# A decoder step on one core: twelve modulation slots computed between the retention heads, a ten-slot weight ring in the second mixture layer, and state updates placed ahead of the norm's scaling

**Profile.** The page is one execution under the profiler, slowest core; times in us unless marked ns, Lnnn a source line. Parts: engine busy times, 40 slices in busy tenths (PEclk is TensorE's granted clock), DMA queues, the critical chain, the costliest instruction groups (busy, mean ns, idle before and its releaser), DMA issues.

```text
span 1363.1 us, 19520 instructions
## 1 busy us (share of the span) xinstructions
PE 1213.8 (89%) x6954; PEld 708.9 (52%) x6966; DVE 475.5 (35%) x1468; ACT 215.4 (16%) x434; POOL 137.2 (10%) x262
## 2 busy tenths in 40 slices
PE   6999986799998989999999999887788899999995
PEld 3786653378685443333445766653365443444343
DVE  1233444341002534444444211024312534444434
ACT  2001214332101310000002110023201310000001
POOL 3331111110001000000000023223300000000000
PEclk9799998899898799999999999888998899999998
DMA  9945665575747589999998879999937389999991
GB/s 362 371 160 216 227 236 207 204 251 202 309 155 315 210 319 395 395 401 393 409 409 343 345 295 390 355 353 377 388 142 278 124 340 403 398 413 406 403 412 63
DMA packets 74514, 421.78 MB, mean 309 GB/s; under 512 B 9384, under 2 KB 10680, under 8 KB 35904
## 3 DMA queue, kind: packets, MB, share of 16 engines
q1 hardware_dynamic: 43488, 314.04, 58.5%
q0 software_dynamic: 29728, 101.20, 19.8%
q10 hardware_dynamic: 1216, 5.39, 1.0%
HBM read 398.43 MB, written 22.14 MB: 309 GB/s over the span
## 4 chain that ended last, share of the span: by engine, by line
PE 73%; DMA 9%; DVE 7%; issue 5%; ACT 2%; DVEq 1%; POOLq 1%; POOL 1%; ACTq 0%; SPq 0%
PE bank L745 71%; DMA ring<-wstream 4%; DMA arena<-kcache 3%; PE bank L788 2%; DVE arena L1951 1%; DMA arena<-vcache 1%; DVE x L1967 1%; DVEq L1946 1%; ACT arena L1486 1%; POOLq L671 1%; ACT xn L1369 1%; DVE arena L1980 1%; DVE arena L1659 1%; POOL arena L674 1%; DMA x<-x_in 0%
## 5 line engine op out<-in xcount | busy, mean ns | idle before, releaser
L745 PE MATMUL bank<-ring,arena 128*64 128x512 f32 (+2 forms) x1856 | 385.5, 561 | 13.2 <-issue 5.8
L745 PE MATMUL bank<-arena 128*32 128x256 f32 (+10 forms) x2016 | 308.3, 425 | 77.8 <-DVE x L1967 20.4
L745 PEld LDWEIGHTS bank<-arena 128*32 128x32 f32 (+5 forms) x2016 | 164.3, 144 | 210.5 <-issue 107.2
L745 PEld LDWEIGHTS bank<-ring,arena 128*64 128x64 f32 (+2 forms) x1856 | 139.3, 139 | 240.6 <-issue 210.6
L1351 ACT ACTIVATE arena<-bank 128x256 f32<-128x256 f32 (+4 forms) x179 | 84.4, 477 | 587.0 <-PE bank L745 506.2
L745 PE MATMUL bank<-h,ring 128*128 128x264 f32 x640 | 147.5, 391 | 0.0
L745 PEld LDWEIGHTS bank<-h,ring 128*128 128x128 f32 x640 | 122.5, 193 | 22.4 <-issue 1.3
L745 PE MATMUL bank<-arena,ring 128*128 128x264 f32 x512 | 121.3, 399 | 2.6 <-DMA ring<-wstream 1.9
L1967 DVE SCALAR_TENSOR_TENSOR x<-bank,mod,x 128x256 f32<-128x256 f32 x256 | 119.3, 475 | 0.0
L745 PEld LDWEIGHTS bank<-arena,ring 128*128 128x128 f32 x512 | 99.9, 197 | 23.3 <-issue 4.9
L1980 DVE TENSOR_TENSOR arena<-bank,arena 128x256 f32<-128x256 f32 x32 | 13.6, 425 | 217.3 <-ACT arena L1486 217.3
(11 more groups left out here) (243 smaller groups left out, 774.9 us busy)
## 6 DMA issues: line engine op xcount, KB each, us to landing
ring<-wstream SPq DMA_DIRECT2D x296, 1024.0 KB, 8.5
arena<-kcache POOLq DMA_DIRECT2D x64, 512.0 KB, 8.0
arena<-vcache POOLq DMA_DIRECT2D x64, 512.0 KB, 7.1
arena<-state POOLq DMA_DIRECT2D x28, 512.0 KB, 4.3
ss_out<-arena POOLq DMA_DIRECT2D x28, 512.0 KB, 3.8
xn<-state POOLq DMA_DIRECT2D x4, 512.0 KB, 5.1
ss_out<-xn POOLq DMA_DIRECT2D x4, 512.0 KB, 5.9
sp_out<-arena ACTq DMA_DIRECT2D x4, 512.0 KB, 2.7
```

What stands on the lines that cost most here:

```text
L745: ins = nc.tensor.matmul(out, w, rhs, start=start, stop=stop, skip_group_check=True)
```

**Starting point.**

| | before |
|---|---|
| median of three runs | 1354.71 us |
| profiled execution, its own time | 1364.73 us |
| its span | 1363.1 us |
| PE busy | 1213.8 us (89%) |
| DVE, ACT, POOL busy | 475.5, 215.4, 137.2 us |
| read from HBM | 398.43 MB |
| chain of waits | PE 73%, DMA 9%, DVE 7%, issue 5% |

**Computes.**

```python
def trunk(x, c, ret_state, past, p):
    for l in range(DEPTH):                                # 0: retention, 1: attention
        sh1, sc1, g1, sh2, sc2, g2 = adaln(c, p['w_mod'][l], p['b_mod'][l], 6)
        h = modulate(rmsnorm(x, p['g_mix'][l]), sh1, sc1)
        ...
        o, s_new = retention_mixer(h, pos, s0, p['w_ret_in'][l], p['w_ret_out'][l])
        ...
        x = x + g1 * o
        h = modulate(rmsnorm(x, p['g_ffn'][l]), sh2, sc2)
        x = x + g2 * hier_moe(h, ...)                     # 32 experts, 2 per token

def retention_mixer(h, pos, S0, w_in, w_out):
    q, k, v, g = jnp.split(h @ w_in, ...)                 # 4 heads, rotary on q and k
    o, S = retention_chunk(S0, q, k, v, lg)               # S_new = gamma * S + k (x) v
    o = o * lax.rsqrt(jnp.mean(o * o, axis=-1, keepdims=True) + EPS)
    return (o * jax.nn.silu(g)) @ w_out, S
```

**Patch.** The four slots of m0b and the eight of m0c (g1, sh2 and sc2) leave their places and become twelve slots S_M0H between v and g in the stream; three are computed in each head, each with its own bank turns, copy, fold and bias. In the heads, VectorE's second pair of states is moved ahead of head_scale, which divides the head's output by its norm. From the second mixture layer on, the ring has ten slots: the six and four more in the region `page`, each with a semaphore of its own; the first of these four waits until the last cached page has been used.

```diff
+RL = 10
-S_M0A, S_M0B, S_RET, S_M0C, S_RO, S_M0D, S_MOE0 = 0, 8, 12, 36, 44, 52, 64
+S_M0A, S_RET, S_M0H, S_G, S_RO, S_M0D, S_MOE0 = 0, 8, 24, 36, 44, 52, 64
...
+        far_ring = page.rearrange("p r n -> p (r n)").rearrange("p (r n) -> p r n", n=SW)
+        def home(n):
+            if n < S_MOE1:
+                return ring[:, n % R, :], slot_in[n % R], 16 * (n // R + 1)
+            lap, j = (n - S_MOE1) // RL, (n - S_MOE1) % RL
+            if j < R:
+                r = (S_MOE1 + j) % R
+                return ring[:, r, :], slot_in[r], 16 * (len(range(r, S_MOE1, R)) + lap + 1)
+            return far_ring[:, j - R, :], far_slot_in[j - R], 16 * (lap + 1)
...
@@ sync
-            stream(S_RET + 2, SLOTS)
+            stream(S_RET + 2, S_MOE1)
+            for n in range(S_MOE1, S_MOE1 + RL):
+                if n < S_MOE1 + R:
+                    sp.wait_ge(slot_used, n - R + 1)
+                elif n == S_MOE1 + R:
+                    result(sp, ("pv", NS - 1))
+                to, arrived, _ = home(n)
+                sp.dma_start(to, wstream[n]).then_inc(arrived, 16)
+            laps = 3 * NE // RL - 1
+            with sp.Fori(0, laps) as lap:
+                for n in range(S_MOE1 + RL, S_MOE1 + 2 * RL):
+                    sp.wait_ge(slot_used, lap * RL + (n - RL + 1))
...
@@ tensor
             mods("m0a")
-            mods("m0b")
             pe.wait_ge(h_ready, 1)
...
+            def mod_row(i):
+                take_slot(S_M0H + i)
+                w = slot(S_M0H + i)
+                ps, full = begin(("mrow", i))
+                for k in range(KT):
+                    rows = slice(k % MG * MW, k % MG * MW + MW)
+                    mm(ps[rows, 0:256], cs[:, k, :], w[:, k, :], k < MG, k >= KT - MG, full if k == KT - 1 else None)
+            def mod_fold(i):
+                moved(pe, ("mrow", i))
+                ps, full = begin(("fold", i))
+                for m in range(2):
+                    mm(ps[:, m * NC:(m + 1) * NC], mrow[:, i % 2, m * P:(m + 1) * P], c_("fold")[:, 0:NC], True, True,
+                       full if m else None)
             for hd in range(RH):
                 if hd + 1 < RH:
                     head_scores(hd + 1)
+                if hd:
+                    mod_fold(3 * hd - 1)
                 head_output(hd)
                 read_states(AT_HEAD[hd][0])
+                mod_row(3 * hd)
                 head_norm(hd)
+                mod_row(3 * hd + 1)
+                mod_fold(3 * hd)
                 if hd == 1:
                     outputs_turn(1)
                 if len(AT_HEAD[hd]) > 1:
                     read_states(AT_HEAD[hd][1])
+                mod_row(3 * hd + 2)
+                mod_fold(3 * hd + 1)
+            mod_fold(11)
...
-            mods("m0c")
             pe.wait_ge(sam_ready, 1)
...
@@ scalar
+            def mod_copy(i):
+                ps = result(act, ("mrow", i))
+                if i > 1:
+                    result(act, ("fold", i - 2))
+                copy(mrow[:, i % 2, :], ps[:, 0:256]).then_inc(free(("mrow", i)), 1)
...
                 scale_pair(6 + 2 * hd)
+                mod_copy(3 * hd)
                 moved(act, ("rs", hd, 1))
...
                 head_root(hd)
                 if hd == 3:
                     sample_rows(2)
+                mod_copy(3 * hd + 1)
                 scale_pair(7 + 2 * hd)
+                mod_copy(3 * hd + 2)
...
@@ vector
+            def mod_bias(i):
+                ps = result(dve, ("fold", i))
+                tt(mod[0][:, 16 + 2 * i:18 + 2 * i, :], ps[:, 0:2 * NC].rearrange("p (t c) -> p t c", c=NC),
+                   bc(vec[:, V_BMOD + 16 + 2 * i:V_BMOD + 18 + 2 * i].unsqueeze(2), [P, 2, NC]), ALU.add) \
+                    .then_inc(free(("fold", i)), 1)
...
                     head_in(hd + 1)
+                if hd:
+                    mod_bias(3 * hd - 1)
                 move_states(AT_HEAD[hd][0])
                 if hd == 1:
                     samples_out(1)
-                head_scale(hd)
+                mod_bias(3 * hd)
                 if len(AT_HEAD[hd]) > 1:
                     move_states(AT_HEAD[hd][1])
+                head_scale(hd)
+                mod_bias(3 * hd + 1)
+            mod_bias(11)
```

More of the change, by code:

```diff
@@ L71 @@
 SLOTS = S_MOE1 + 3 * NE
-MODS = {"m0a": (S_M0A, 8, 0, 1), "m0b": (S_M0B, 4, 8, 1), "m0c": (S_M0C, 8, 12, 1), "m0d": (S_M0D, 12, 20, 1),
+MODS = {"m0a": (S_M0A, 8, 0, 1), "m0d": (S_M0D, 12, 20, 1),
         "kvm": (S_KVM, 8, 32, 1), "m1b": (S_M1B, 4, 40, 2), "m1c": (S_M1C, 8, 44, 1), "m1d": (S_M1D, 4, 52, 1)}
@@ L181, in plan_turns @@
             scores(hd + 1)
+        if hd:
+            t.add(("fold", 3 * hd - 1), L[1])
         output(hd)
         rows(AT_HEAD[hd][0])
+        t.add(("mrow", 3 * hd), L[0])
         t.add(("gn", hd), X2)
+        t.add(("mrow", 3 * hd + 1), L[2])
+        t.add(("fold", 3 * hd), L[1])
         if hd == 1:
@@ L188, in plan_turns @@
             rows(AT_HEAD[hd][1])
+        t.add(("mrow", 3 * hd + 2), L[0])
+        t.add(("fold", 3 * hd + 1), L[3])
+    t.add(("fold", 11), L[1])
     for i in range(8):
@@ L507, in build @@
         slot_used = sem("slot_used")
+        far_slot_in = [sem(f"far_slot_in{r}") for r in range(RL - R)]
         state_in = [sem(f"state_in{r}") for r in range(SB)]
@@ L574, in build @@
                for l in range(2)]
+        far_ring = page.rearrange("p r n -> p (r n)").rearrange("p (r n) -> p r n", n=SW)
[7 more added lines that the diff above has]
+            return far_ring[:, j - R, :], far_slot_in[j - R], 16 * (lap + 1)
         def slot(n, rows=KT):
-            return ring[:, n % R, :].rearrange("p (k c) -> p k c", k=rows)
+            return home(n)[0].rearrange("p (k c) -> p k c", k=rows)
         def result(eng, key):
@@ L637, in _ @@
             rest_of_constants()
-            stream(S_RET + 2, SLOTS)
+            stream(S_RET + 2, S_MOE1)
[10 more added lines that the diff above has]
+                    sp.wait_ge(slot_used, lap * RL + (n - RL + 1))
+                    to, arrived, _ = home(n)
+                    sp.dma_start(to, wstream[ds(lap * RL + n, 1)].rearrange("a p n -> p (a n)")).then_inc(arrived, 16)
+            for n in range(S_MOE1 + (laps + 1) * RL, SLOTS):
+                sp.wait_ge(slot_used, n - RL + 1)
+                to, arrived, _ = home(n)
+                sp.dma_start(to, wstream[n]).then_inc(arrived, 16)
         @block.gpsimd
@@ L753, in take_slot @@
             def take_slot(n):
-                pe.wait_ge(slot_in[n % R], 16 * (n // R + 1))
+                _, arrived, count = home(n)
+                pe.wait_ge(arrived, count)
                 first_of_slot[0] = n > 0
@@ L977, in _ @@
                     read_states(AT_HEAD[hd][1])
+                mod_row(3 * hd + 2)
+                mod_fold(3 * hd + 1)
+            mod_fold(11)
             for i in range(8):
-                n = S_RET + 16 + i
+                n = S_G + i
                 take_slot(n)
@@ L1611, in _ @@
             nc.vector.tensor_copy(hs[:, :, 0:NS], h[:, :, TP:T]).then_inc(hs_ready, 1)
-            add_bias("m0b", [(mod[0][:, 16:24, :], V_BMOD + 16)])
             dve.wait_ge(rest_in, 32)
@@ L1783, in residual @@
                 tt(x[:, :, TP:T], x[:, :, TP:T], ms[:], ALU.add).then_inc(x_ready, 1)
+            moved(dve, ("fold", 10))
+            moved(dve, ("fold", 11))
             residual("rout", mod[0][:, 8 * GT1:8 * GT1 + 8, :])
-            add_bias("m0c", [(mod[0][:, 24:40, :], V_BMOD + 24)])
             def first_max(v, most, is_max, weight, first, best):
@@ L2269, in weight_stream @@
     s[S_M0A:S_M0A + 8] = m0[0:8]
-    s[S_M0B:S_M0B + 4] = m0[8:12]
-    s[S_RET:S_RET + 24] = column_slots(w_ret_in)
-    s[S_M0C:S_M0C + 8] = m0[12:20]
+    s[S_RET:S_RET + 16] = column_slots(w_ret_in)[0:16]
+    s[S_M0H:S_M0H + 12] = m0[8:20]
+    s[S_G:S_G + 8] = column_slots(w_ret_in)[16:24]
     s[S_RO:S_RO + 8] = w_ret_out.reshape(2, KT, P, 4, 256).transpose(3, 0, 2, 1, 4).reshape(8, P, SW)
```

**Effect.** About level: a run takes 0.49% less time than it did.

| | before | after |
|---|---|---|
| median of five runs | 1354.83 us (1354.21 to 1357.22) | 1348.81 us (1346.63 to 1351.99) |
| ratio to before, 95% interval | | 0.9951 (0.9932 to 0.9969) |
| profiled execution, its span | 1363.1 us | 1350.2 us |

The change gains 6.0 us, where 16.5 us were forecast; 1348.81 us lies above the range of 1329 to 1347 us. The two profiled executions lie 12.9 us apart. The one of before took 1364.73 us, 9.9 us over its median; the one of after took 1351.99 us, 3.2 us over. So the two traces show about 7 us more than the medians do, and have to be read stage by stage.

The account below looks back on a forecast made before the run. TensorE was taken to carry the path where the change acts, except a few microseconds held by transfers or VectorE. Opening -7, output projection -13, heads +7, second mixture -3.5 gave -16.5 us: 1338 us, range 1329 to 1347.

Parts of the forecast that it names:

- Opening: Ahead of q: without m0b's four slots (10.95 us), about 4 us of input modulation is exposed; gain 7 us.
- Heads: Twelve slots arrive, 19 us in all, less 10 us of idle time saved and 2 us filled elsewhere; loss 7 us.
- 2 us filled elsewhere: In the heads: the added slots fill 2 us more of TensorE's idle time, besides the waits for the states.
- The waits for the states: In the heads: 6.34 us idle per head falls to 3 us with states updated first; 10 us saved over three heads.
- The price of a slot: In the heads: each modulation slot costs TensorE 1.6 us, 19 us for all twelve.
- Before the output projection: m0c's 14.82 us on TensorE goes, exposing about 2 us of gating of the last g tile; gain 13 us.
- Ring of ten: Second mixture: ten slots cannot raise the rate and gain only the half idle slice of 6.9 us; gain 3.5 us.
- its stream is saturated: Second mixture: the stream is saturated from its fourth slice on, so ten slots cannot raise the rate.
- The sum: Whole kernel: -7 - 13 + 7 - 3.5 = -16.5 us, so 1338 us.
- The rival named: Heads: streamed slots delay states' stores and loads, 8 us exposed in each of four, 1370 us; slower by over 0.2%: 0.04.

**Why the prediction was wrong.**

The direction was right, the size was not: 16.5 us were forecast and 6.0 us measured (ratio 0.9951, interval 0.9932 to 0.9969).

**The main cause of what was measured.** The gain comes from updating the second pair of states ahead of the norm's scaling. That one line moved in the kernel before, by itself, takes 16 us off (1343.0 against 1359.0 us, ratio 0.9877). The twelve slots and the ring of ten without it take off nothing clear (1356.5 against 1358.9 us, ratio 0.9986, interval 0.9964 to 1.0008). Put together, they gain less than the order alone, because the first slot's bias, which VectorE adds ahead of the states, makes the states wait again: on one chip the order alone took 1343.0 us and the change without its ring of ten 1347.5, with 4.6 and 7.7 us of waits for the states. With only that bias put behind them, the changed kernel takes 1341.5 us (ratio 0.9884, interval 0.9857 to 0.9911).

The stages of eight profiled executions, one of each kernel, in us, with the granted clock of the heads. The first three have the slots of g1, sh2 and sc2 in their old places, the other five have them in the heads:

| kernel | heads begin | heads | g to output projection | output projection to second mixture | second mixture |
|---|---|---|---|---|---|
| before | 193.1 | 83.5 (0.88) | 80.7 | 734.3 | 247.2 |
| before, with the ring of ten | 195.2 | 85.4 (0.88) | 80.8 | 726.4 | 247.1 |
| before, states ahead of the scaling | 192.5 | 67.3 (0.95) | 80.3 | 728.6 | 250.3 |
| after | 192.4 | 97.5 (0.88) | 67.6 | 720.6 | 247.8 |
| after, with the ring of six | 189.2 | 93.5 (0.93) | 69.4 | 717.7 | 247.9 |
| after, sums of forget values later | 188.5 | 93.5 (0.93) | 67.7 | 722.9 | 246.1 |
| after, scaling ahead of the states | 191.7 | 104.5 (0.87) | 67.7 | 724.9 | 246.2 |
| after, first bias behind the states | 189.7 | 83.5 (0.98) | 69.3 | 724.4 | 246.2 |

The same code differs by up to 4 us in a stage of the retention layer from one execution to the next, so a term of a few microseconds has to be read from several of them.

**Opening, forecast 7 us gained** by taking the four g1 slots away ahead of q. Right up to the start of q: 44.62 to 37.90 us, with 3.64 us of modulation exposed where 4 were forecast. Wrong as a term of the sum: at the first head's scores only 0.7 us of it is left in the pair (193.1 to 192.4 us), and 2.9 us in the mean of the traces (193.6 us in the three with the old order of slots, 190.8 us in the four with the new one and the sums in their place). GpSimd issues the 64 small loads of cached forget values one every 1.52 us until about 102 us. Before, TensorE reached their sums at 111.95 us without a wait; now it waits 1.85 to 2.06 us for them, in all four. In two of the four it then needs 5.59 us for matmuls that took 3.92 before, in the other two 3.89. With these sums one slot later the wait is gone, and the kernel takes 1345.6 us against 1347.5, a difference within the noise. The step that failed is "Gain 7 us": nothing was asked about what TensorE, once early, would meet next. About 2 us of the loss are that wait; the rest goes with a lower granted clock in q, k and v (0.98 before and 0.96 after in the pair), whose cause stays open.

**Heads, forecast 7 us lost; in the profiled pair this is the largest miss.** The forecast was twelve slots at 1.6 us, 19 us, less 10 us of waits for the states and 2 us filled elsewhere. The heads lost 14.0 us (83.5 to 97.5 us) in the pair. Two other executions of the same heads took 93.5 us, and one other of the old heads 85.4, so that the loss is 8 to 14 us, 10 us in the mean.

- The 2 us filled elsewhere did not come. TensorE's idle time in the heads other than for the states is 7.6 us before and 7.6 us after. This step failed.
- The waits for the states fell by 10.3 us (17.3 to 7.0), as forecast; 3 us each were expected and 2.99, 0.99 and 2.99 us were left. The path was told a little wrong: the states come behind the bias of the first slot, but that bias waits for a fold that stands behind the matmuls of two slots, not one.
- The price of a slot was right where the clock was high. The kernel before with only the order of the states takes 67.3 us for the heads with 4.6 us idle for the states; the changed kernel with the bias put behind takes 83.5 us with 1.6 us idle. At a granted clock of 0.95 and 0.98, twelve slots therefore cost 16.2 + 3.0 = 19.2 us.
- In the heads of the changed kernel as it is, TensorE was busy for 24.4 us more than before in the profiled pair (58.6 to 83.0), and for 19.6 us more in the kernel with a ring of six (78.2). The sum had no term for the clock, which was 0.88 and 0.93 in these two. With the waits for the states down to 1.6 us, the same instructions run at 0.98, and TensorE is busy for 74.4 us: 8.6 and 3.9 us less, besides 5.4 and 6.1 us less of waiting.

What sets the clock within a head is not settled. In the third head, after the same wait of 2.99 us, the read of the states took 1.73 us in the trace of the changed kernel and 1.13 us in the one with the sums later (1.04 where nothing is waited for), so the length of the wait alone does not decide it. The Trainium skill, in "TensorE: Matmul & The Clock Gate", section "Part 1: The HAM clock gate", says that the array has two clock states, 1.2 and 2.4 GHz, and that activity lifts the throttle. This case agrees in kind: in the heads after, the matmuls of a modulation slot take 1.07 us ahead of a wait of 2.99 us for the states, and 1.94 us behind it.

**Before the output projection, forecast 13 us gained** by taking the eight slots of sh2 and sc2 away. Right: from the start of g to the output projection 80.7 us became 67.6, 13.1 us less, with 1.67 us of gating exposed where 2 were forecast; 12.3 us less in the mean of the traces.

**Ring of ten, forecast 3.5 us gained.** Not found: the second mixture takes 247.8 us after and 247.2 before, and 247.1 with the ring alone, though its transfers then end 16 us ahead of the last sum instead of 8. With the ring alone the kernel took 1356.3 us against 1359.0 (ratio 0.9970, interval 0.9948 to 0.9992), which does not exclude 3.5 us; but the change without it gained no less (ratio 0.9922 against 0.9951). What the traces place is the wait for the stream, 0.6 to 1.6 us with six slots and none with ten. The step that failed is the reading "its stream is saturated", with the half idle slice at its start counted as time won. TensorE waited for the stream twice there, 0.6 us in all; thirteen times in the 16 pairs of experts it waited 0.75 us for VectorE's additions, at its own 15.5 us for a pair. A busy DMA share of 0.96 said only that the ring was being refilled as fast as TensorE freed it. The Trainium skill, in "Perfetto Trace Analysis", section "Identifying the Most-Contended Engine", warns that occupancy misleads for DMA and asks for the memory's utilization instead. Here that too stood high, at 387 GB/s, while the transfers cost under a microsecond; the idle time of TensorE and its releaser told it.

**The sum.** Read at the output projection in the pair, the three terms that lie ahead of it come to -0.7 + 14.0 - 13.1 = +0.2 us, not -13. In the means of the traces above they come to -2.9 + 10.4 - 12.3 = about -5 us. Unchanged code, from the output projection to the second mixture, took 13.7 us less in the pair. Part of that is the choice of the two executions, which lie 9.9 and 3.2 us over their medians, but not all: this stretch took 726.4 to 734.3 us in the three traces with the old order of slots, and 717.7 to 724.9 us in the five with the new one, 7.7 us less in the mean. The prediction had no term for it, and its cause stays open.

**The rival named**, states stored and loaded late behind the streamed slots, did not come: in the heads ScalarE nowhere waits for a state's load, though a state's store took 7.4 us to land, where it took 3.8.

**What to carry to other kernels.**

Work moved into a gap fills it only if nothing that ends the gap comes to depend on the moved work; put its last steps (copy, fold, bias) behind the work the gap was waiting for. A short wait of TensorE that comes back in every round can cost more than its length where the granted clock of that stretch is below 1 (12.7 us of waits removed, 16.2 us won), so look at that clock before summing idle times. One profiled execution is not the kernel: the same heads took 93.5 and 97.5 us. And before a queue is called the limit, look for the compute engine's idle time that it ends: here 0.6 us in 247.

**What the runs showed of the hardware.**

- Moving one line of VectorE's program took 12.7 us of TensorE's waits out of the heads (17.3 to 4.6 us) and shortened them by 16.2 us, the granted clock going from 0.88 to 0.95.
- With the same instructions, the heads with their twelve slots ran at a granted 0.87 with 16.5 us of waits for the states, at 0.88 with 7.0 us, at 0.93 in two other executions with 7.7 us each, and at 0.98 with 1.6 us. TensorE was busy in them for 80.5, 83.0, 78.2, 78.3 and 74.4 us.
- In five traces with ten slots in the ring TensorE never waited for the stream in the second mixture, in three with six slots it waited 0.6 to 1.6 us; the share of the DMA engines was 0.93 to 0.94 with ten slots and 0.95 to 0.96 with six, at 382 to 388 GB/s.
- The slots streamed in the heads raised the transfers there from 194 to 274 GB/s, and the time of a state's store from 3.8 to 7.4 us, without a wait on the path.
